# A hybrid decoder layer on eight cores: boundary pairs, new engine lists, and a bound on the outstanding weight loads

## The chip, the cores and the metric

The kernel runs on all 8 cores of one Trainium2 chip as one program. Each core owns 128 prompt rows and one sample row and exchanges nothing with the others. The metric is the device time of the slowest core in microseconds (us); a change counts as faster or slower when it moves the time by more than 2%.

## What is computed

One layer of a decoder with a pooling branch and a differential attention branch, for a prompt of 1024 rows and 8 single-row samples with 512 cached rows. All of it is float32.

```python
h = rms_norm(x, g_mix)
z = h @ w_in                       # u | q | k | v | two gates
pool_out = pool_mixer(u)           # trailing means of 2, 4, 8, 16 rows minus the row, per-group map, scale
A1, A2 = softmax(q1 k1), softmax(q2 k2)      # causal, rotary, 8 heads
o = rms_norm((A1 - lam * A2) @ v) * (1 - lam_init)
merged = sigmoid(g1) * (pool_out @ w_pool_proj) + sigmoid(g2) * (o @ w_attn_proj)
x = x + merged @ w_o
x = x + square(relu(rms_norm(x) @ w_up)) @ w_down
y = rms_norm(x, g_final)
```

D_MODEL is 1024, the hidden width of the MLP 4096. The keys' and values' sample rows come through a page table.

## The kernel before

**Weights as units.** All weights are cut into 129 units of 128 output columns by 1024 inputs (512 KB each; one of 256 KB). A unit is loaded by SyncE into one of 20 slots (`load(j)`), split by ScalarE into a high part `w_hi` (L1070) and by VectorE into a bfloat16 rest `w_lo` = raw - high (L1325). The activations are kept as such pairs too (`h_own`, `ax_hl`, `o_hl`, `m_hl` for the merged rows, `x1_hl`, printed x_hl, and `ff_hl`). A product of a unit is eight hi matmuls (L742: w_hi against both parts, 260 columns) and eight lo matmuls (L752: w_lo against the high part, 130 columns) into one PSUM bank; ScalarE copies the low half out (`low_out`, `pair_low`: L1078, L1169) and VectorE adds the two (L1333, L1343), which frees the bank.

**Order.** TensorE follows ITEMS, the sum of three lists. PHASE1: keys of the four head pairs ("K", and "Kc" p, c for a third of the columns), the pooling inputs "u", the queries "q" and two gates. PHASE2: scores "S" h, transposes of the combined map "T" h, the map times the normed input "AX" p (eight tiles for a pair of heads), the values "V" h and the head's output "O" h, which multiplies V's weight with the AX result (`outputs`), gates between them, then the square sums "osq", a broadcast "qbc" for the sample's queries and "obc". PHASE3: gates 10 to 15, the sample's scores, weights and sums ("scores", "weights", "osum", "odiag"), "grp" (the pooling map), and then the plain units "pool", "attn", "wo", "up", "down". With the two scores "S" the head's softmax follows on VectorE ("mask": maximum; "coef", "comb": the difference of the maps) and ScalarE ("exp").

ScalarE and VectorE each follow a list written out by hand, ACT_ITEMS and DVE_ITEMS: ("split", j) is their half of unit j's split, ("ax", p, i) and ("axs", p, i) take an AX tile out and split it, ("xn", k) is a tile of the normed input, ("ksplit", h) a head's keys, ("sp", g) the product of page g of cached keys with the broadcast query (L1573 and its sum L1574), ("ovar", r) a variance of the outputs. An engine does nothing ahead of its list's order. GpSimd moves keys and queries between partitions, gathers the pages, does the windows of the pooling mixer (`pool_windows`, L1855 to L1862, with a power of the variances, L1837, between them) and the squares of x1.

**Slots.** SLOT gives each unit a slot in the order of TensorE's items; a load waits until the unit that had the slot is done. Seven slots are there in the first phase; two hold the weight of a key pair until its third "Kc". From unit 41 (UP_TO_INV, gate 13) on the regions of the earlier phases are free, and 15 slots serve the rest; the 77 last loads are plain units.

**Boundaries.** "attn" makes the merged rows, "wo" reads all of them; "wo" makes x1, "up" reads all of it. The first unit of "wo" and of "up" waits for each tile or pair of tiles of its input (`simple` with `ready`: s_mlo in twos, s_x1lo one by one), does its eight hi products, and then its eight lo ones. The next unit follows. ("n2",), the square sums of x1, stands behind up 1.

## Time and profile before

| | us |
|---|---|
| runs (three) | 456.88, 460.48, 475.17 |
| median | 460.48 |
| the profiled execution, time | 460.12 |
| its span on the slowest core (core 2) | 458.3 |
| spans of all cores | 448.0 to 458.3 |

The trace is of core 2. Times in its rows are counted from the start of the span. A row of the timeline has the start, the duration, the engine, the line, the operation with output and inputs, and in brackets how long the engine sat idle before it and what ended that. Matmuls overlap each other, so their rate is read from start to start. "Issue" stands where no releaser is seen. A wait for several semaphores is put down to the one that came last by the profile.

### The profile page before, as it was taken

What the parts mean: (1) busy time and instruction counts of PE and PEld (TensorE: products, weight loads), DVE (VectorE), ACT (ScalarE), POOL (GpSimd) and SP (SyncE); (2) the same over time, 40 slices, a digit from 0 to 9 for tenths busy, and PEclk for the clock granted to TensorE, in tenths of its full rate; (3) what the DMA queues carried; (4) which work ended last, traced back from release to release, by engine and by line L of the source; (5) the groups of instructions that cost most, each with busy time, mean ns of one, the idle gap of its engine ahead of it and who ended that gap; (6) DMA issues with size and microseconds to landing.
All of it is one profiled execution on the core that took longest, in us unless ns stands there. A gap on an engine that the chain in (4) does not pass through costs nothing.

```text
span 458.3 us, 8770 instructions; the slowest of 8 cores (448.0 to 458.3 us)
## 1 busy us (share of the span) xinstructions
PE 410.6 (90%) x3494; PEld 360.2 (79%) x3494; DVE 373.6 (82%) x601; ACT 274.9 (60%) x463; POOL 65.4 (14%) x95
## 2 busy tenths in 40 slices
PE   0999999997998579989999888779988999989994
PEld 0888688886876469989899778448987999989994
DVE  2694896677688999889687777968998989979994
ACT  4875341334344959576566333748577889998941
POOL 0001003301230300000000832952011000000000
PEclk9999999998999879999999997989988999999999
DMA  6687318568488902150410678918999999999901
GB/s 182 226 289 205 101 51 224 152 202 231 111 266 260 284 22 94 37 194 1 162 71 19 202 272 241 280 46 238 333 318 340 282 328 334 341 313 317 340 14 46
DMA packets 30760, 91.29 MB, mean 199 GB/s; under 512 B 5120, under 2 KB 9728, under 8 KB 30592
## 3 DMA queue, kind: packets, MB, share of 16 engines
q1 hardware_dynamic: 27296, 80.16, 55.2%
q0 software_dynamic: 3424, 10.59, 7.8%
q8 instruction: 27, 0.44, 0.4%
q14 instruction: 13, 0.11, 0.1%
HBM read 83.81 MB, written 2.19 MB: 188 GB/s over the span
## 4 chain that ended last, share of the span: by engine, by line
PE 27%; issue 24%; DVE 11%; ACT 3%; DMA 2%; POOL 2%; DVEq 0%; POOLq 0%; ACTq 0%
PE ps L742 16%; PE ps L752 8%; DVE w_lo L1325 3%; DMA k_pages<-in_cache_k,page_x 2%; PE ps L938 2%; POOL o_rstd L1837 1%; DVE k_pages L1573 1%; ACT n_hi L1127 1%; POOL k_pages L1889 1%; ACT w_hi L1070 1%; PE ps L1001 1%; DVE prob L1519 1%; DVE o_diag L1627 0%; DVE ax L1556 0%; DVE x_hl L1357 0%
## 5 line engine op out<-in xcount | busy, mean ns | idle before, releaser
L1325 DVE TENSOR_TENSOR w_lo<-w_raw,w_hi 128x1024 bf16<-128x1024 f32 x129 | 151.2, 1218 | 11.7 <-ACT w_hi L1070 11.2
L1070 ACT ACTIVATE w_hi<-w_raw 128x1024 fp32r<-128x1024 f32 x129 | 129.0, 1047 | 40.5 <-DMA w_raw<-in_w_units 40.5
L797 PE MATMUL ps<-x_hi,w_hi 128*128 128x342 f32 x144 | 64.5, 448 | 2.9 <-issue 2.9
L1078 ACT ACTIVATE low<-ps 128x130 f32<-128x130 f32 (+1 forms) x60 | 16.1, 276 | 58.6 <-PE ps L752 58.3
L742 PE MATMUL ps<-h_own,w_hi 128*128 128x260 f32 x288 | 47.1, 309 | 0.7 <-DVE gates L1333 0.7
L799 PE MATMUL ps<-x_hi,w_lo 128*128 128x342 bf16 x144 | 47.6, 331 | 0.0
L798 PE MATMUL ps<-x_lo,w_hi 128*128 128x342 f32 x144 | 46.4, 322 | 0.0
L887 PE MATMUL ps<-weightsT,n_hi 128*128 128x512 f32 (+7 forms) x256 | 44.5, 316 | 0.4 <-DVE ax L1556 0.2
L742 PEld LDWEIGHTS ps<-h_own,w_hi 128*128 128x128 f32 x288 | 39.9, 202 | 4.9 <-issue 4.1
L887 PEld LDWEIGHTS ps<-weightsT,n_hi 128*128 128x128 f32 x256 | 39.5, 189 | 3.8 <-issue 1.2
L742 PE MATMUL ps<-x_hl,w_hi 128*128 128x260 f32 x256 | 40.0, 297 | 1.6 <-DVE x_hl L1357 1.6
L742 PE MATMUL ps<-ff_hl,w_hi 128*128 128x260 f32 x256 | 38.4, 292 | 1.3 <-ACT w_hi L1070 1.3
L742 PEld LDWEIGHTS ps<-x_hl,w_hi 128*128 128x128 f32 x256 | 33.4, 191 | 2.2 <-DVE x_hl L1357 2.0
L742 PEld LDWEIGHTS ps<-ff_hl,w_hi 128*128 128x128 f32 x256 | 32.5, 189 | 1.5 <-issue 1.5
L797 PEld LDWEIGHTS ps<-x_hi,w_hi 128*128 128x128 f32 x144 | 29.4, 204 | 3.1 <-issue 3.0
L799 PEld LDWEIGHTS ps<-x_hi,w_lo 128*128 128x128 bf16 x144 | 14.1, 98 | 17.9 <-issue 1.0
L798 PEld LDWEIGHTS ps<-x_lo,w_hi 128*128 128x128 f32 x144 | 27.7, 193 | 0.0
L752 PE MATMUL ps<-h_own,w_lo 128*128 128x130 bf16 x288 | 23.7, 224 | 2.4 <-DVE w_lo L1325 2.4
L1817 POOL DMA_DIRECT2D k_raw<-k_rot x32 | 15.8, 503 | 61.4 <-DVE k_rot L1455 61.4
L1078 ACT ACTIVATE low<-ps,g_mix 128x256 f32<-128x256 f32 x32 | 14.6, 467 | 15.6 <-PE ps L892 15.5
L892 PE MATMUL ps<-weightsT,n_lo 128*128 128x256 bf16 (+7 forms) x256 | 22.4, 228 | 0.3 <-DVE n_lo L1503 0.3
L1519 DVE CUSTOM_DVE_ANT_0 prob<-ps,mask 128x1024 f32<-128x1024 f32 x16 | 18.9, 1221 | 3.7 <-PE ps L858 3.6
(249 smaller groups left out, 779.0 us busy)
## 6 DMA issues: line engine op xcount, KB each, us to landing
w_raw<-in_w_units SPq DMA_DIRECT2D x128, 512.0 KB, 8.5
x_raw<-in_x_keys_t SPq DMA_DIRECT2D x8, 513.0 KB, 13.8
k_raw<-k_rot POOLq DMA_DIRECT2D x32, 128.2 KB, 5.2
n_raw<-in_x_keys_n SPq DMA_DIRECT2D x8, 512.0 KB, 8.8
x_own<-in_x_own_t SPq DMA_DIRECT2D x1, 1032.0 KB, 17.2
out_u_t<-u_all POOLq DMA_DIRECT2D x1, 576.0 KB, 7.5
out_k_t<-k_own POOLq DMA_DIRECT2D x4, 130.0 KB, 4.4
q_raw<-q_r POOLq DMA_DIRECT2D x8, 65.0 KB, 4.8
```

What stands on the lines that cost most here:

```text
L742: pe.matmul(out, w_hi[s_][:, w], moving(i), start=start and i == 0, stop=False)
L752: mm = pe.matmul(out[:, 0:n], w_lo[s_][:, w], top(moving(i)[:, 0:n]), start=False, stop=stop and i == kts - 1)
L797: pe.matmul(out, w_hi[s_][:, w], x_hi[:, c, kt], start=kt == 0, stop=False)
L798: pe.matmul(out, w_hi[s_][:, w], x_lo[:, c, kt], start=False, stop=False)
L799: mm = pe.matmul(out, w_lo[s_][:, w], top(x_hi[:, c, kt]), start=False, stop=kt == KT - 1)
L887: pe.matmul(out[:, :, RUN * kt:], n_hi[:, kt, d], at_hl[:, :, a0:a1], start=kt == 0, stop=False)
L892: mm = pe.matmul(out[:, 0:2, RUN * kt:], n_lo[:, kt, d], top(at_hl[:, 0:2, a0:a1]), start=False, stop=kt == KT - 1)
L1070: act.activation(w_hi[SLOT[j]][:, 0:n], w_raw[SLOT[j]][:, 0:n], ACT.Copy).then_inc(s_whi, 1)
L1078: act.activation(low_of(u, n), lo_part(u, n), ACT.Copy, scale=scale).then_inc(s_low, 1)
L1325: dve.tensor_tensor(w_lo[s_][:, 0:n], w_raw[s_][:, 0:n], w_hi[s_][:, 0:n].bitcast(F32), ALU.subtract).then_inc(s_wlo, 1)
L1519: dve.tensor_tensor_reduce(prob[:, i % 4], src, mask[:], -SCALE, 3.0e38, ALU.add, ALU.min, nbias[:, i % 4:i % 4 + 1]).then_inc(s_max, 1)
L1817: pool.dma_start(k_raw[dst, 2 * p + hh], k_rot[p][src, x]).then_inc(s_shuf[p], 16)
```

## The change

**Lists.** PHASE1, PHASE2 and PHASE3 are reordered: the third pair's keys ("Kc" 2, 0 and 2, 1) go ahead of u and q 0 and its last third behind q 2; S 4 goes ahead of V 1, S 6 ahead of V 2; V 3, V 5 and several gates are placed between T and O; O 5 goes behind T 7; "scores" goes ahead of gate 11 and gate 14 ahead of "osum". ACT_ITEMS and DVE_ITEMS are written anew, with the same items. The slots follow.

**SyncE.** From unit 41 on, load j waits until load j-4 has landed.

**`outputs`.** The wait for all eight AX tiles of the pair becomes a wait for two tiles at a time, inside the hi products of the first head.

**`boundary_pair`.** The first two units of "wo" and of "up" are interleaved: six hi and six lo products of the first, the same of the second, then the last two of each kind of both. Only the first unit waits for tiles.

**`early`.** bank_free remembers a bank that it has waited for, and product asks for it before it waits ahead.

```diff
@@ lists (the parts that the text speaks of)
-    ("Kc", 2, 1), ("u", 3), ("q", 0), ("q", 1), ("Kc", 2, 2), ("q", 2), ("q", 3), ("q", 4), ("Kc", 3, 0), ("q", 5), ("q", 6),
+PHASE1 = [("K", 0), ("sums",), ("Kc", 1, 0), ("rb",), ("Kc", 1, 1), ("Kc", 1, 2), ("Kc", 2, 0), ("Kc", 2, 1), ("u", 0),
+    ("q", 0), ("u", 1), ("u", 2), ("u", 3), ("q", 1), ("q", 2), ("Kc", 2, 2), ("q", 3), ("Kc", 3, 0), ("q", 4), ("q", 5),
...
+    ("AX", 0), ("V", 0), ("S", 4), ("V", 1), ("T", 2), ("O", 0), ("gate", 6), ("O", 1), ("T", 3), ("gate", 7), ("S", 5),
+    ("AX", 1), ("S", 6), ("V", 2), ("T", 4), ("O", 2), ("V", 3), ("O", 3), ("T", 5), ("gate", 8), ("gate", 9), ("S", 7),
+    ("AX", 2), ("V", 4), ("T", 6), ("V", 5), ("O", 4), ("T", 7), ("O", 5), ("osq", 0), ("qbc",), ("obc", 0), ("AX", 3),
...
@@ ACT_ITEMS
-    ("split", 95), ("split", 96), ("split", 97), ("up", 28), ("up", 29), ("up", 30), ("split", 98), ("split", 99),
-    ("split", 100), ("split", 101), ("split", 102), ("split", 103), ("split", 104), ("up", 31), ("down", 0, 0),
+    ("split", 60), ("attn", 3), ("split", 61), ("attn", 4), ("split", 62), ("attn", 5), ("attn", 6), ("split", 63),
+    ("split", 64), ("attn", 7), ("split", 65), ("wo", 0), ("split", 66), ("split", 67), ("split", 68), ("wo", 1),
...
+    ("split", 97), ("split", 98), ("split", 99), ("split", 100), ("split", 101), ("up", 28), ("up", 29), ("split", 102),
+    ("split", 103), ("up", 30), ("up", 31), ("split", 104), ("down", 0, 0), ("split", 105), ("split", 106), ("split", 107),
@@ DVE_ITEMS
-    ("smax",), ("odg", 1), ("split", 42), ("scoef",), ("split", 43), ("split", 44), ("split", 45), ("split", 46),
-    ("split", 47), ("split", 48), ("split", 49), ("split", 50), ("plhl",), ("gate", 11), ("gate", 12), ("oinv", 1),
+    ("split", 14), ("split", 15), ("rotate", 2, 2), ("split", 16), ("split", 17), ("split", 18), ("split", 19), ("q", 3),
...
+    ("sp", 0), ("ax", 3, 3), ("ax", 3, 4), ("sp", 1), ("axs", 3, 1), ("ax", 3, 5), ("ax", 3, 6), ("sp", 2), ("ax", 3, 7),
+    ("V", 6), ("axs", 3, 2), ("axs", 3, 3), ("V", 7), ("sp", 3), ("O", 6), ("O", 7), ("split", 41), ("split", 42),
+    ("split", 43), ("gate", 10), ("ovar", 1), ("smax",), ("split", 44), ("odg", 1), ("split", 45), ("scoef",), ("split", 46),
+    ("split", 47), ("split", 48), ("gate", 11), ("gate", 12), ("oinv", 1), ("gate", 13), ("gate", 14), ("split", 49),
@@ SyncE, load(j)
+                if j >= UP_TO_INV:
+
+                    sp.wait_ge(s_w[SLOT[j - 4]], 16 * LOADS[j - 4])
@@ TensorE
+                early.add(g)
...
-                        pe.wait_ge(ready, i // per + 1)
+                        pe.wait_ge(ready, base + i // per + 1)
...
+            def boundary_pair(items, moving, ready, per, early_kts):
+
+                js = [UNIT_NO[item] for item in items]
+                for half in (range(early_kts), range(early_kts, KT)):
+                    for item, j in zip(items, js):
+                        s_ = SLOT[j]
+                        out = bank(item, 2 * NT)
+                        if half[0] == 0:
+                            unit_ready(j)
+                            bank_free(item)
+                        for kt in half:
+                            if item == items[0] and kt % per == 0:
+                                pe.wait_ge(ready, kt // per + 1)
+                            pe.matmul(out, w_hi[s_][:, kt * P:(kt + 1) * P], moving(kt), start=kt == 0, stop=False)
+                        if half[0] == 0:
+                            pe.wait_ge(s_wlo, j + 1)
+                        for kt in half:
+                            mm = pe.matmul(out[:, 0:NT], w_lo[s_][:, kt * P:(kt + 1) * P], top(moving(kt)[:, 0:NT]),
+                                           start=False, stop=kt == KT - 1)
+                        if half[-1] == KT - 1:
+                            mm.then_inc(s_use, 1)
...
             def outputs(h):
                 j = UNIT_NO[("V", h)]
-                pe.wait_ge(s_axlo, PAIRS * (h // 2 + 1))
                 bank_free(("O", h))
-                product(("O", h), j, lambda kt: flat2(ax_hl[:, kt, h % 2]), P, KT).then_inc(s_use, 1)
+                product(("O", h), j, lambda kt: flat2(ax_hl[:, kt, h % 2]), P, KT, ready=s_axlo if h % 2 == 0 else None, per=2,
+                        base=PAIRS * (h // 2)).then_inc(s_use, 1)
...
+                elif kind in ("wo", "up") and item[1] < 2:
+                    if item[1] == 0:
+                        pair = (item, (kind, 1))
+                        if kind == "wo":
+                            boundary_pair(pair, lambda kt: flat2(m_hl[:, kt]), s_mlo, 2, KT - 2)
+                        else:
+                            boundary_pair(pair, lambda kt: flat2(x1_hl[:, kt]), s_x1lo, 1, KT - 2)
```

## Rows read from the trace of the kernel before

**Rows 1.** The page, its first part: busy time, share of the span, instructions.
```profile
PE 410.6 (90%) x3494; PEld 360.2 (79%) x3494; DVE 373.6 (82%) x601; ACT 274.9 (60%) x463; POOL 65.4 (14%) x95
```

**Rows 2.** Stretches: length, busy us of PE, PEld, DVE, ACT, POOL, granted clock, DMA share, GB/s.
```profile
110.60:120.00 9.40, 9.35 (x49) 6.97 (x50) 7.48 (x10) 4.40 (x7) 4.46 (x9) 0.82 0.86 248
...
144.00:172.00 28.00, 19.97 (x136) 15.97 (x136) 27.77 (x48) 19.50 (x37) 4.49 (x9) 0.82 0.61 173
...
306.00:319.00 13.00, 11.58 (x99) 10.42 (x99) 11.24 (x28) 10.43 (x22) 3.21 (x2) 0.87 0.62 182
...
356.00:400.00 44.00, 44.00 (x471) 42.62 (x470) 41.01 (x49) 38.93 (x59) 0.00 (x0) 1.00 0.98 320
```

**Rows 3.** Waits of PE: line and releaser, us in total, times, the longest.
```profile
PE ps L858 <- DVE k_lo L1353: 3.9, 1, 3.9
...
PE ps L742 <- issue: 2.8, 1, 2.8
...
PE ps L858 <- DVE nbias L1519: 2.1, 2, 1.1
...
PE ps L912 <- DVE weightsT L1540: 1.3, 1, 1.3
PE ps L742 <- ACT w_hi L1070: 1.3, 1, 1.3
```

**Rows 4.** Timeline of PE at the boundaries wo, up, and in up.
```profile
334.01 0.80 PE L742 MATMUL ps<-m_hl,w_hi 128*128 128x260 f32 x2 [1.85 <-DVE m_hl L1353]
...
337.83 1.21 PE L742 MATMUL ps<-m_hl,w_hi 128*128 128x260 f32 x8
...
349.83 0.65 PE L742 MATMUL ps<-x_hl,w_hi 128*128 128x260 f32 x2 [1.41 <-DVE x_hl L1357]
...
353.32 2.57 PE L1001 MATMUL ps<-sq_own,ones 128*128 128x130 f32 x16
355.64 1.20 PE L742 MATMUL ps<-x_hl,w_hi 128*128 128x260 f32 x8
356.68 0.65 PE L752 MATMUL ps<-x_hl,w_lo 128*128 128x130 bf16 x8
357.13 1.21 PE L742 MATMUL ps<-x_hl,w_hi 128*128 128x260 f32 x8
```

**Rows 5.** Timeline of PE and ACT about the start of ("Kc", 3, 0).
```profile
108.23 1.06 ACT L1070 ACTIVATE w_hi<-w_raw 128x1024 fp32r<-128x1024 f32 x1 [1.65 <-DMA w_raw<-in_w_units]
...
110.65 0.40 PE L797 MATMUL ps<-x_hi,w_hi 128*128 128x342 f32 x1 [2.87 <-issue]
```

**Rows 6.** Timeline of DVE and PE about O 6.
```profile
265.55 1.23 DVE L1573 TENSOR_TENSOR k_pages<-ps,k_pages 128x1024 f32<-128x1024 f32 x1 [2.65 <-DMA k_pages<-in_cache_k,page_x]
...
276.57 2.04 PE L742 MATMUL ps<-ax_hl,w_hi 128*128 128x256 f32 x8 [3.12 <-DVE v_own L1333]
```

**Rows 7.** Timeline of POOL and DVE in the pool mixer.
```profile
289.50 0.74 POOL L1859 TENSOR_TENSOR pooled<-window_b,inv_n 128x128 f32<-128x128 f32 x1
...
293.14 9.00 POOL L1859 TENSOR_TENSOR pooled<-window_a,inv_n 128x128 f32<-128x128 f32 x1
...
293.20 8.62 DVE L1325 TENSOR_TENSOR w_lo<-w_raw,w_hi 128x512 bf16<-128x512 f32 x8
```

**Rows 8.** Timeline of ACT and DVE ahead of ("down", 0, 3).
```profile
406.86 0.37 ACT L1169 ACTIVATE low<-ps 128x260 f32<-128x260 f32 x1
...
410.23 0.70 DVE L1353 TENSOR_TENSOR ff_hl<-ff_s,ff_hl 128x520 fp32r<-128x520 f32 x1 [2.46 <-ACT ff_hl L1184]
```

**Rows 9.** Loads: landing, ACT's wait from 284 us on, SyncE's issues, the last unit.
```profile
DMA to landing us min/median/max: 3.2/8.5/20.1
...
ACT w_hi L1070 <- DMA w_raw<-in_w_units: 2.1, 3, 0.8
...
292.64 135.45 SPq L658 DMA_DIRECT2D w_raw<-in_w_units  x77
...
448.47 1.20 PE L742 MATMUL ps<-ff_hl,w_hi 128*128 128x260 f32 x8
```

166 lines of the change are left out of this document (79 added, 87 removed), and 25 rows, old and new, of tables (ACT_ITEMS, DVE_ITEMS, PHASE2).

## The prediction

> **What bounds the kernel now.** I read the page first. TensorE is busy for 90% of the span and VectorE for 82% [rows 1]. So TensorE is the long pole, and what can be won lies in its idle stretches and in the half-clock stretches behind them. The table of busy time by stretch says which stage has what limit [rows 2]: in 356 to 400 us TensorE is busy throughout at full clock, and nothing is to be had there; in 144 to 172 us TensorE is busy for 19.97 of 28.00 us while VectorE is busy for 27.77, so VectorE sets that stretch; 110.6 to 120 us runs at a granted clock of 0.82. The waits of TensorE, summed by releaser, give the list of gaps [rows 3], and the timeline places them. Full rate is read in the up units: a unit of eight hi and eight lo products starts every 1.49 us, a hi product taking 0.13 and a lo one 0.056 (start to start, eight of each) [rows 4].
>
> The profiled execution has a span of 458.3 us and a time of 460.1, so 1.8 us lie around it; the median of the runs is 460.48. I sum against the span and take the difference off the median.
>
> **1. The first list (K, u, q).** Before ("Kc", 3, 0) TensorE stood for 2.87 us: ScalarE's split of the second K weight began at 108.23, after 1.65 us of waiting for its load, which had its slot only when ("Kc", 2, 2) was done [rows 5]. Then part of the next 9.4 us ran at half clock: 0.18 of them at an 0.82 mean is 1.7 us lost [rows 2]. In the new list the two K weights take the slots of u1 and u2, free some 10 us before use, so this wait goes: 2.9 + 1.7 = 4.6 us. But loads for q5, q6, q7 now wait for the end of ("Kc", 2, 2) and q3, and both side lists put split 19 ahead of ("q", 3). VectorE, coming late to free the two PSUM banks that q and gates share, makes q5 and q6 wait about 2 us. Net -2.6. The following stretch belongs to VectorE [rows 2]; its new list starts the first mask about as much earlier and has two 1.2 us steps (one n_lo, one split) fewer before the first AX, but ScalarE's last ("xn", 7) is later. I take -3.5 at the end of AX 0, bounds 0 (VectorE gives nothing back) and -7 (all of its 3.9 us k_lo wait goes too [rows 3]).
>
> **2. The middle list.** S 4 and S 6 move ahead of V, S 5 gets two units before it, and O 5 now lies between the last transposes and qbc. Of the waits on the score reader (2.1 in two) about one, and the 1.3 us before qbc [rows 3], get 1.5 us units as cover: -2.0, bounds 0 and -3.
>
> **3. From AX 3 to grp.** O 6 stood 3.12 us and then ran at half clock, because VectorE had waited for the key pages until 265.55, did two page products (1.23 us, and as long again for the sums: 2.4) and only then the last AX steps [rows 6]. outputs() now waits for two tiles at a time: six hi products, 6 x 0.13 = 0.8 us, can go before the last wait. Against it, the new VectorE list puts the third page product (2.4 us) ahead of ("ax", 3, 7), and pages are asked for a unit (1.5 us) later because O 5 stands before osq 0. I count O 7 as ending 1.0 us later. Next comes the pool mixer: TensorE waited 2.8 us for it (the "issue" wait [rows 3]), since one GpSimd step of 128x128 took 9.00 us, while VectorE ran eight splits back to back in 8.62 us [rows 7]. The same step shows 0.74 us four microseconds earlier [rows 7]. The new list has three splits there, then gates that wait for other engines. So about 5 x 1.08 = 5.4 us come off GpSimd's chain; its o_power step starts 1.8 us later (three splits ahead of ("ovar", 1)), and it ends 3.6 us sooner. So TensorE, 1.0 us later, becomes the limit there: grp starts 2.8 - 1.0 = 1.8 us sooner. With no gap the half clock behind it goes too (0.87 granted in 306 to 319 [rows 2], 0.13 x 13 = 1.7, of which I take 1.5). Sum -3.3, taken as -3.0; bounds -6 (O 6's half clock goes as well) and +3 (the page products come 3 us late and nothing else helps).
>
> The Trainium skill (SBUF — State Buffer, "SBUF: two separate sides") says that VectorE and GpSimd share a port pair as an exclusive lock, and that whoever starts first has it for the whole instruction. The trace agrees that one blocks the other, but the 9.00 us show GpSimd losing to the whole burst rather than to one instruction; by that wording it would have waited for one split of some 1.1 us, something else would have made the 9.00, and the 3.0 us of this part would not be won: the sum would be -8.5 and the time 452.
>
> **4. The boundary pairs.** Before, wo 0 did six hi products, waited 1.85, resumed at 334.01, and wo 2 began at 337.83: 3.82 us for what is 2 x 0.13 + 8 x 0.056 + 1.49 = 2.2 at full rate [rows 4]. Now six hi and six lo products of both units, 12 x 0.186 = 2.2 us, precede the last wait instead of 0.78, and only 4 x 0.186 = 0.75 us follow it. ScalarE's new list has two splits before ("attn", 7), which makes the last merged tiles some 0.9 us later. New end 334.01 + 0.9 + 0.75 = 335.7: -2.2 at full clock, -1.4 at half; I take -2.0. For up: 349.83 + 0.75 = 350.6 against 353.32 [rows 4]: -2.7 or -2.0; I take -2.5. Both second units' weights are split long before, and their banks are free. The set that keeps a bank's wait from being emitted twice costs nothing.
>
> **5. Unit ("down", 0, 3).** It stood 1.3 us [rows 3]. The row names a weight, but what came last was ff_hl: ScalarE took up the low part of up 30 at 406.86, behind seven splits, and VectorE's ff_hl ran from 410.23 to 410.93 [rows 8]. The new list has two splits there: -1.0.
>
> **6. Given back.** In 356 to 400 us VectorE is busy 41.01 of 44.00 and ScalarE 38.93 [rows 2]. The boundary stalls were when they caught up with splits. If TensorE comes 4.5 us sooner, some bank is freed late: +1.0, bounds 0 and +4.5 (all of it). For small waits of the new lists that no row can show I add +1.5, bounds 0 and +3.
>
> **7. SyncE's wait.** From unit 41 on, load j waits until load j-4 has landed. Behind it on SyncE stand later weight loads and the x1 load, nothing else; ScalarE waits for them. In 356 to 400 us the DMA share is 0.98 at 320 GB/s, so a 512 KB load costs 1.6 us and four outstanding would each land in about 6.5 us, against 8.5 in the median with 3.2 as the least [rows 2, 9]. A new load is asked for with three, 4.8 us of work, still queued, so the queues don't run dry. ScalarE waited for loads only 2.1 us after 284 us [rows 9]. I cost it at nothing; bounds 0 and the rival below. A gain is excluded, because nothing waits for a load there.
>
> The end behind the last unit is not touched. Sum: -3.5 - 2.0 - 3.0 - 2.0 - 2.5 - 1.0 + 1.0 + 1.5 = -11.5 us: span 446.8, time 460.5 - 11.5 = 449.0.
>
> **Rivals.**
> *GpSimd's 9 us step stays* (452, 8%). It is slow for another reason than the burst of splits, and the wait and half clock at grp stay: 449.0 + 3.0. For it: eight splits in 8.62 us took no longer than usual, so they show no conflict [rows 7]. Against: the step's length is the burst's length. This is where the rule quoted from the Trainium skill (SBUF — State Buffer, "SBUF: two separate sides") would lead.
> *Only the pairs work* (455, 19%). The early gains are lost in VectorE's stretch and at the page products; 4.5 + 1.0 of parts 4 and 5 stay: 460.5 - 5.5. For it: 27.77 of 28 us, and the page wait [rows 2, 6]. Against: the cure of a 2.87 us slot wait is plain.
> *The reordered lists cost what the pairs save* (460, 13%). VectorE and ScalarE can't follow in the up stage. For it: 41.01 of 44.00 us. Against: the new VectorE list has made fewer splits by up 1 (67, not 72), so it asks less of it early.
> *Loads become the limit* (472, 10%). If the 8.5 us to landing come from outside the core's own queue, they stay with four outstanding: a load then takes 8.5 / 4 = 2.1 us. The last 77 were asked for over 135.45 us from 292.64, 1.76 each [rows 9]; the extra 0.37 us x 77 is 28 us. The last one now lands at some 428.1 + 8.5 = 436.6 and is used at 448.47, which less the two splits (2.3 us) leaves 9.6 us of slack, or 5 when the pairs have brought the end forward. 449 + 28 - 5 = 472. It decides from about 7.3 us to landing with four outstanding (4 x (1.76 + 5 / 77)); below that TensorE sees nothing. Against it: 3.2 us for a load alone.
> *More than forecast* (441 to 445, 5%): O 6's half clock goes and nothing is given back.
> The forecast has 45%, with its own range 445 to 453.
>
> **Numbers.** 2% of 460.5 is 9.2 us, about what a measurement of this kernel can tell from no change. Of the forecast's 45 some 38 lie below 451.3; with the 5 of the best case and 2 of the rival with 452: faster 0.45. Within 2%: 7 + 6 + 19 + 11 = 0.43. Slower: the load rival and a bad end of the list rival, 0.12. The range for 8 in 10 is 442 to 461: it leaves out the load rival and the ends.
>
> **What would show it.** In the new profile: no wait of 2.9 before ("Kc", 3, 0); a 128x128 GpSimd step of at most 4 us; no wait before grp; after the wo and up waits 0.75 us to the next unit, and full clock in 335 to 356; O 6 waiting as long as before or longer; landing near 6.5 us in the last half with the DMA share unchanged. I am wrong if w_hi waits for loads appear after 330 us, if the pair units still run at half clock, or if new waits of over 1.5 us stand in 115 to 125 us.

## The result, and the profile after

| | before | changed |
|---|---|---|
| runs of the first comparison, us | 456.88, 458.34, 460.48, 475.17 | 465.11, 466.07, 467.05, 487.57 |
| median, us | 459.41 | 466.56 |
| ratio | | 1.0187 (95% interval 1.0129 to 1.0245) |
| again (`changed_again`), cores at full clock, us | 456.36, 457.65 | 457.29, 458.37, 459.66 |

The forecast was 449.0 in a range of 442 to 461. The changed kernel is no faster. The first comparison put it at 466.6, outside that range; against the 2% its interval decides nothing. The number can't be understood without the chip's clock: in all its executions there, some cores ran part of the time at a granted clock of 0.81, as cores do under either kernel in some executions, so most of the 7.2 us between the medians is not the change's own. The profiled execution shows it. First the cores' spans and clocks, then core 4 in stretches (length, busy us of PE, PEld, DVE, ACT, POOL, granted clock, DMA share, GB/s):

```profile
core 2: 456.8 us, clock 0.972
core 3: 453.2 us, clock 0.972
core 4: 463.3 us, clock 0.916
...
core 6: 462.8 us, clock 0.909
```

```profile
0.00:20.00 20.00, 8.29 (x44) 6.89 (x45) 8.97 (x9) 12.10 (x13) 0.52 (x8) 1.00 0.65 215
20.00:160.00 140.00, 136.15 (x878) 110.82 (x875) 101.36 (x164) 55.61 (x89) 22.37 (x41) 0.81 0.58 170
160.00:185.00 25.00, 17.23 (x117) 14.40 (x117) 21.84 (x40) 19.09 (x35) 2.57 (x6) 0.71 0.56 160
185.00:340.00 155.00, 144.74 (x1279) 126.86 (x1278) 130.58 (x240) 97.13 (x191) 30.41 (x33) 0.99 0.51 169
```

0.81 lies between the two levels of 0.5 (1.2 GHz, called half clock below) and 1.0 (2.4 GHz, full clock), and it holds on TensorE while it is busy for 136 of 140 us; the four cores of the other die have 0.97 or 0.98 over the same stretch. The Trainium skill (TensorE: Matmul & The Clock Gate, "Seeing it yourself") tells of a peak-current limiter that takes a whole die to 13/16, 81.2%, once three of its cores run dense matmuls. The figure agrees. The condition does not: here all four cores of the other die were as busy (126.11 to 128.26 of 140 us) without it, and in `new_mended` cores 2 and 3 had 0.82 and 0.81 in 20 to 160 us while cores 0 and 1 of the same die had 0.96 and 0.98. So from here on I read core 2 of the changed kernel, which has none of it, and compare kernels by the spans of cores whose mean clock is above 0.95, averaged over all executions of the kernel. By that measure the kernel before has 451.5, 451.8, 451.6, 451.4 and 452.5 us in the five groups of runs, and the changed kernel 453.0 in the first comparison and 453.1 in the second (each to about 0.7): in the second it is 1.3 us longer than the kernel before on the same chip (451.8), to about 0.8, where 11.5 less were forecast.

**Where the time went.** The ends of TensorE's units, averaged over the cores at full clock in one profile each (before: all eight; changed: the eight of `changed_again`), give the lengths of the stages:

| stage | before | changed | forecast | measured |
|---|---|---|---|---|
| to the end of gate 2 | 141.7 | 143.3 | | +1.6 |
| to the end of AX 0 | 42.0 | 43.1 | -3.5 with the row above | +1.1 |
| to O 5 | 64.5 | 64.2 | -2.0 | -0.3 |
| to O 7 | 28.8 | 30.8 | +1.0 | +2.0 |
| to grp | 26.1 | 22.2 | -4.0 with the row below | -3.9 |
| to attn 7 | 23.5 | 22.9 | | -0.6 |
| to wo 2 | 7.7 | 7.8 | -2.0 | +0.1 |
| to wo 7 | 7.5 | 7.6 | | +0.1 |
| to up 2 | 10.0 | 10.9 | -2.5 | +0.9 |
| to down 7 | 92.8 | 92.9 | -1.0 | +0.1 |

With the 2.5 given back that the forecast set against these, its sum was -11.5; the measured one is +1.1. One profile of eight cores gives a whole length to about 1 us, and a single stage more closely.

The rows of the changed kernel that answer to [rows 2], core 2, with the columns as above:

```profile
110.60:120.00 9.40, 7.34 (x53) 5.67 (x52) 5.21 (x6) 4.39 (x6) 4.11 (x9) 1.00 1.00 290
...
120.00:126.00 6.00, 5.60 (x41) 5.20 (x42) 4.49 (x9) 2.57 (x4) 0.00 (x0) 0.72 0.59 204
...
144.00:172.00 28.00, 17.81 (x133) 14.66 (x132) 26.81 (x45) 20.53 (x37) 4.47 (x9) 0.88 0.63 176
306.00:319.00 13.00, 11.23 (x114) 10.35 (x114) 11.26 (x24) 12.00 (x24) 2.29 (x2) 1.00 0.83 263
356.00:400.00 44.00, 44.00 (x466) 42.18 (x466) 42.47 (x50) 37.96 (x56) 0.00 (x0) 1.00 0.95 306
```

On this core the half clock of [rows 2] is gone from 110.6 to 120 and from 306 to 319. The first has only moved: 120 to 126 us, right behind a new wait, have 0.72. Over the eight cores, in the same profiles as the table, TensorE fell to half clock between 60 us and gate 2 on two cores before (0 and 2) and falls on three now; between grp and attn 7 it fell on all eight before and falls on one now. And VectorE, busy for 7.48 us in 110.6 to 120 before, is busy for 5.21 now. The waits of TensorE, answering to [rows 3], show what took the place of the old ones:

```profile
PE ps L756 <- DVE w_lo L1358: 4.7, 1, 4.7
PE ps L884 <- DVE nbias L1552: 2.9, 2, 1.7
PE ps L884 <- issue: 2.6, 1, 2.6
PE ps L746 <- DVE q_r L1366: 2.5, 2, 2.1
PE ps L851 <- DVE x_hl L1390: 1.9, 2, 1.2
...
PE ps L746 <- DVE u_all L1522: 1.2, 1, 1.2
```

The 3.9 us for k_lo are gone, and there are 4.7 for w_lo, where 2.4 stood before, in the same stretch from gate 2 to AX 0. The 2.9 before ("Kc", 3, 0) are gone, and there are 2.1 before q 5 and 1.2 before u 2. All the new ones name VectorE.

The first list, answering to [rows 5]: the timeline of ScalarE, VectorE and TensorE.

```profile
110.02 0.42 ACT L1138 ACTIVATE k_own<-k_rot 128x256 f32<-128x256 f32 x1 [7.82 <-DVE k_rot L1488]
...
111.51 1.22 DVE L1358 TENSOR_TENSOR w_lo<-w_raw,w_hi 128x1024 bf16<-128x1024 f32 x1 [1.53 <-ACT w_hi L1103]
...
118.46 1.22 DVE L1358 TENSOR_TENSOR w_lo<-w_raw,w_hi 128x1024 bf16<-128x1024 f32 x1 [1.79 <-ACT w_hi L1103]
...
120.03 1.47 PE L746 MATMUL ps<-h_own,w_hi 128*128 128x260 f32 x8 [2.10 <-DVE q_r L1366]
```

ScalarE stands for 7.82 us in kout 2, which copies the rotated keys out, with four splits behind it in its list. Before, kout 2 stood behind these splits and did not wait. VectorE, whose splits follow ScalarE's, stands in its turn, and TensorE waits for VectorE.

The pool mixer, answering to [rows 7]:

```profile
288.16 4.08 POOL L1888 TENSOR_TENSOR window_b<-window_a 128x783 f32<-128x783 f32 x1
...
297.03 1.32 POOL L1892 TENSOR_TENSOR pooled<-window_a,inv_n 128x128 f32<-128x128 f32 x1
...
304.95 0.39 PE L746 MATMUL ps<-pooled_hl,w_hi 128*128 128x260 f32 x1
```

The step of 9.00 us takes 1.32, and grp starts without a wait. But GpSimd still loses time beside splits: the longest step is now one of 4.08 us that took 1.48 before. From the start of o_rstd (the power of the variances) to its last step GpSimd takes 14.8 us in place of 18.8, so 4.0 us came off its chain, where 5.4 were forecast.

The up boundary, answering to [rows 4]:

```profile
345.51 1.42 DVE L1358 TENSOR_TENSOR w_lo<-w_raw,w_hi 128x1024 bf16<-128x1024 f32 x1
...
346.85 0.60 DVE L1390 SCALAR_TENSOR_TENSOR x_hl<-x,g_mlp,x_hl 128x130 fp32r<-128x130 f32 x2
347.24 0.85 PE L851 MATMUL ps<-x_hl,w_hi 128*128 128x260 f32 x2 [1.22 <-DVE x_hl L1390]
347.38 0.41 DVE L1799 TENSOR_TENSOR x<-ps,x 128x260 f32<-128x260 f32 x1
...
350.61 0.78 PE L851 MATMUL ps<-x_hl,w_hi 128*128 128x260 f32 x2
351.19 0.44 PE L855 MATMUL ps<-x_hl,w_lo 128*128 128x130 bf16 x2
351.39 0.78 PE L851 MATMUL ps<-x_hl,w_hi 128*128 128x260 f32 x2
```

TensorE stands for 1.22 us ahead of its third pair of tiles, with all the products that were to fill the wait still behind it, and at half clock afterwards: two hi products take 0.78 us and two lo products 0.44, where the same form takes 0.48 and 0.29 at full clock (`pairs_split66`, core 0). VectorE makes the tiles it waits for behind a split of 1.42 us. That split is split 66, the weight of the pair's second unit, up 1: VectorE's new list has it between wo 5 and wo 6, so it is not made long before, as part 4 assumed.

SyncE's wait, answering to [rows 9], for all loads from 284 us on:

```profile
DMA to landing us min/median/max: 3.3/6.3/10.1
```

```profile
SPq L658 <- DMA w_raw<-in_w_units: 91.0, 68, 3.6
```

It bites in 68 of its 88 loads, and a load lands in 6.3 us in place of 9.1 over the same stretch before (the 8.5 of [rows 9] is the median of all loads).

### The profile page after: what moved, and what is told of

Its sections match the earlier page's. It is cut to its first block, busy times and chain, and to the rows that moved or that the text cites. A ratio compares the mean times of both kernels' runs of the same rounds, so it can differ in the third digit from the quotient of the medians.

```text
span 463.3 us, 8842 instructions; the slowest of 8 cores (453.0 to 463.3 us)
## 1 busy us (share of the span) xinstructions
PE 421.6 (91%) x3494; PEld 368.9 (80%) x3494; DVE 372.9 (80%) x601; ACT 275.0 (59%) x463; POOL 60.0 (13%) x95
## 4 chain that ended last, share of the span: by engine, by line
PE 47%; issue 25%; DVE 14%; DMA 9%; ACT 2%; POOL 1%; SPq 0%; DVEq 0%; POOLq 0%; ACTq 0%
PE ps L746 15%; PE ps L756 7%; DVE w_lo L1358 7%; PE ps L803 5%; PE ps L801 5%; PE ps L802 5%; DMA w_raw<-in_w_units 4%; PE ps L774 2%; PE ps L778 2%; DMA x_raw<-in_x_keys_t 2%; PE ps L781 2%; DMA n_raw<-in_x_keys_n 2%; PE ps L964 2%; DMA k_pages<-in_cache_k,page_x 1%; PE ps L851 1%
## 5 line engine op out<-in xcount | busy, mean ns | idle before, releaser
L801 PE MATMUL ps<-x_hi,w_hi 128*128 128x342 f32 x144 | 69.7, 484 | 0.0
L803 PE MATMUL ps<-x_hi,w_lo 128*128 128x342 bf16 x144 | 51.6, 358 | 0.0
L802 PE MATMUL ps<-x_lo,w_hi 128*128 128x342 f32 x144 | 49.9, 346 | 0.0
L746 PE MATMUL ps<-x_hl,w_hi 128*128 128x260 f32 x240 | 36.1, 292 | 0.0
L801 PEld LDWEIGHTS ps<-x_hi,w_hi 128*128 128x128 f32 x144 | 33.3, 231 | 0.1
L802 PEld LDWEIGHTS ps<-x_lo,w_hi 128*128 128x128 f32 x144 | 31.7, 220 | 0.0
L746 PEld LDWEIGHTS ps<-x_hl,w_hi 128*128 128x128 f32 x240 | 30.5, 188 | 0.0
L756 PE MATMUL ps<-h_own,w_lo 128*128 128x130 bf16 x288 | 24.9, 232 | 4.7 <-DVE w_lo L1358 4.7
L756 PEld LDWEIGHTS ps<-h_own,w_lo 128*128 128x128 bf16 x288 | 18.2, 102 | 6.7 <-DVE w_lo L1358 5.0
## 6 DMA issues: line engine op xcount, KB each, us to landing
x_raw<-in_x_keys_t SPq DMA_DIRECT2D x8, 513.0 KB, 12.8
```

What stands on the lines that cost most here:

```text
L746: pe.matmul(out, w_hi[s_][:, w], moving(i), start=start and i == 0, stop=False)
L756: mm = pe.matmul(out[:, 0:n], w_lo[s_][:, w], top(moving(i)[:, 0:n]), start=False, stop=stop and i == kts - 1)
L801: pe.matmul(out, w_hi[s_][:, w], x_hi[:, c, kt], start=kt == 0, stop=False)
L802: pe.matmul(out, w_hi[s_][:, w], x_lo[:, c, kt], start=False, stop=False)
L803: mm = pe.matmul(out, w_lo[s_][:, w], top(x_hi[:, c, kt]), start=False, stop=kt == KT - 1)
```

## The experiments

The measure of each is the mean span of the cores at full clock, with its standard error, against that of the kernel before on the same chip. Where there were enough runs with all cores at full clock, the ratio of the times stands beside it.

**1. The changed kernel again.** No edit.

> The changed kernel, once more and unaltered, beside the others. In its first profile four cores had a granted clock of 0.81 from 21 to 181 us and spans of 457 to 463, and four had none of it and spans of 453 to 457. The kernel without SyncE's wait took 460.0 us here. Theory: that clock is no work of the change (mean clocks of 0.92 on two cores appeared in three of the 28 runs of the kernel before as well, at 468 to 472 us), so most runs now lie at 459.5 to 461 with clocks of 0.96 to 0.98. Rival: SyncE's wait or the denser first phase brings it about, and runs of 465 to 467 are the rule again.

457.29, 458.37 and 459.66 with all cores at full clock, against 456.36 and 457.65 of the kernel before, which had a mean clock of 0.84 to 0.92 on some cores in five of its seven executions here, the changed kernel in one of four. So that clock comes with either kernel, and the first theory holds. What sets it off is open: nothing here was made to tell.

**2. SyncE's wait.** Added alone to the kernel before, and taken alone from the changed one:

```diff
+                if j >= UP_TO_INV:
+                    sp.wait_ge(s_w[SLOT[j - 4]], 16 * LOADS[j - 4])
```

> The kernel before with SyncE's wait for load j-4 from unit 41 on, and nothing else. My part 7 said nothing: 460 within 1. The rival that loads become the limit says 472 or more with waits of w_hi after 330 us. Between them: if the bound delays the splits at the boundaries, up 2 ends 1 to 3 us later and the time is 462 to 463.

> The changed kernel without SyncE's wait for load j-4; all else as changed. In the changed kernel's profile the wait held SyncE 91 us in 68 loads, but TensorE waited only 0.8 us for w_hi on core 2, so the theory that the wait costs nothing expects the same time as the changed kernel, 466 us within 1.5, and the same stage ends (up 2 at 352 to 356 us on cores at full clock). The rival that bounded loads make ScalarE and VectorE late at the up boundary (up 0 ended 7.8 us after wo 7 instead of 4.0) expects that gap to fall back to 4 us and the time by 3 us or more. As for the granted clock of 0.81 that four cores of the changed kernel showed from 21 to 181 us: it lies ahead of the first load that the wait touches, so it should be as frequent here.

`wait_only`: 451.8 (0.4) against 451.5 (0.2), ratio 1.0009 (0.998 to 1.0039). `new_no_wait`: 452.8 (0.4), ratio 1.0036 (0.9998 to 1.0074), its median 460.0. The wait costs nothing that can be measured, in either kernel. The landing fell as computed (6.4 us in the median on core 5 of `wait_only`, against 9.1 on core 2 before, from 284 us on), and nobody was waiting for it.

**3. The lists alone.** The kernel before with the three PHASE lists and both engine lists of the changed one.

> The kernel before with the new lists alone (PHASE1 to PHASE3, ACT_ITEMS, DVE_ITEMS): old outputs, no boundary pairs, no wait on SyncE. Theory: the lists are what keeps the forecast gain away. On cores at full clock gate 2 then ends 1 to 3 us later than before, O 7 some 3 us later, gate 15 some 2 us sooner, and the last unit within 2 us of before; and if the 0.81 clock of 21 to 181 us comes from the new first list, cores with a mean clock near 0.91 appear and the time is 464 to 467. Rival: the lists gain what was forecast (8.5 us, 452) and the pairs or the wait lose it.

456.1 (0.5) against 451.5, ratio 1.0094 (1.0064 to 1.0123): the lists cost 4.6 us. None of its seven executions showed the 0.81, so nothing says that the lists bring it, but the kernel before showed it there in only 5 of 28. At wo they lengthen attn 7 to wo 2 from 7.7 to 10.7 us in the mean, and all eight cores fall to half clock in it, against four before. O 5 to O 7 takes 30.8 us with the old `outputs`, as in the changed kernel with the new: `outputs` gained nothing there.

**4. The first list alone,** up to gate 2, and then with two steps of ScalarE put elsewhere:

```diff
-    ("kout", 1), ("kout", 2), ("split", 16), ("split", 17), ("split", 18), ("split", 19),
+    ("kout", 1), ("split", 16), ("split", 17), ("split", 18), ("split", 19), ("kout", 2),
...
-    ("xn", 1), ("qsplit",), ("gate", 1), ("xn", 2), ("ksmp", 0),
+    ("xn", 1), ("gate", 1), ("xn", 2), ("qsplit",), ("ksmp", 0),
```

> The kernel before with the new order up to gate 2 alone (PHASE1 and both engine lists up to that gate), everything behind it as before. My part 1 said 3.5 us sooner at the end of AX 0. The theory from the traces: the 2.87 us wait before the third page of keys has only moved, to u 2 or u 3 (2.0 to 2.2 us behind a split of VectorE whose load came late) and to q 5 and q 6 (1 to 2 us), so gate 2 ends 1 us later than before and AX 0 up to 2 us later, and the time is 459 to 461. Rival: the loss at AX 0 comes from the order behind gate 2 (S 1 before gate 3): then this kernel ends AX 0 at the time of before or sooner and takes 455 to 458.

> The kernel with the new first list alone (461.1 to 462.4 us) with two steps of ScalarE moved: kout 2 behind splits 16 to 19, not ahead of them, and qsplit behind gate 1 and xn 2. In that kernel ScalarE stood 7.8 us in kout 2 for the rotated keys and 8.1 us in qsplit for the queries, and VectorE, which splits after ScalarE, stood 1.5 us for split 16 and 4.4 us for n_hi behind it. Theory: these two steps are what costs VectorE its lead; AX 0 then ends 2 to 3 us sooner than in that kernel and the time is 459. Rival: the loss comes from TensorE's own stand of 2.2 us before u 2 or u 3 and from the slots; then nothing changes at AX 0 and the time stays at 461.5.

> The new first list with only kout 2 moved behind splits 16 to 19 on ScalarE (qsplit stays). Both moves together took the mean core span from 455.7 to 453.0 (before: 451.5). If kout 2 is the larger part, as the 7.8 us stand of ScalarE suggests, the mean core span is 453.5 and the time 460.5; if qsplit ahead of xn 2 is, with its 4.4 us of VectorE behind n_hi, it is 455 and 461.5.

`first_list`: 455.7 (0.5) against 451.8 (0.5): the first list alone costs some 4 us, nearly what all lists cost. `first_act`: 453.0 (0.4) against 451.6 (0.2), ratio 1.0056 (1.0026 to 1.0085): the two moves give 2.7 of the 4 back. `first_kout`: 454.8 (0.8) against 451.4 (0.6), so kout 2 is worth about 1 us and qsplit about 1.7, the smaller and the larger the other way round than I expected, at errors that leave it open which is larger. ScalarE's waits in 90 to 172 us on core 3, of `first_list`:

```profile
ACT q_smp L1114 <- DMA q_raw<-q_r: 8.1, 1, 8.1
ACT k_own L1108 <- DVE k_rot L1458: 7.8, 1, 7.8
```

and of `first_act`, where the second is gone:

```profile
ACT w_hi L1073 <- DMA w_raw<-in_w_units: 13.2, 8, 6.6
ACT n_hi L1130 <- DMA n_raw<-in_x_keys_n: 6.9, 3, 3.9
...
ACT q_smp L1114 <- DMA q_raw<-q_r: 1.4, 1, 1.4
```

In the kernel before, ScalarE on core 3 waited 5.6 us for q_raw and not at all for k_rot. ScalarE's 15.9 us in two steps that nobody needed yet become waits for the loads themselves; VectorE's wait for n_hi on this core falls from 4.9 to 1.4 us, and the stretch from gate 2 to AX 0 from 43.4 to 41.0, a microsecond under before. The end of gate 2 stays 2.3 us late (144.0), and so AX 0 still ends 1.4 us later than before. TensorE's waits from 50 us to gate 2 sum to 4.1 us in the mean of the eight cores, against 2.4 before. What causes them was not taken apart, so that part of the loss stays open.

**5. The last list alone,** from O 7 on.

> The old lists up to O 7 and the new ones from there on (PHASE3 and both engine lists), without pairs, outputs or wait. With all new lists and no pairs, wo 2 ended 10.7 us after attn 7 against 7.6 before, and gate 13 to grp took 13.6 us against 15.3. Theory: GpSimd's short step brings grp 1.5 to 2 us sooner and ScalarE's two splits ahead of attn 7, with loads that come late, cost 3 us at wo; the time is 459 to 461, and with the 3.5 us of the first list this makes the 462.3 of all lists. Rival: the back lists are a gain by themselves (456) and the middle one costs as much as the first.

452.8 (0.4) against 451.6, ratio 1.0046 (1.0015 to 1.0077). O 7 to grp is 1.0 us shorter (25.1 against 26.1), attn 7 to wo 2 3.1 longer, wo 7 to up 2 0.7 shorter. As expected, the gain at grp is real and more than lost at wo.

**6. The pairs alone,** and then with their second unit's low weight made in time:

```diff
-    ("wo", 5), ("wo", 6), ("split", 65), ("wo", 7), ("split", 66),
+    ("split", 65), ("wo", 5), ("wo", 6), ("split", 66), ("wo", 7),
```

> The kernel before with the boundary pairs alone (and the set that remembers a bank): old lists, old outputs, no wait on SyncE. My forecast for this part was 4.5 us: 456. If the pairs do in the old lists what they did in the changed kernel (wo 2 half a us to 2 us sooner, the up boundary no better), the time is 458 to 460. No core should show a mean clock near 0.91 if that came from the lists; if it comes by chance, or from the pairs, some will.

> The kernel with the pairs alone, with VectorE's splits of units 65 and 66 moved ahead of the last two x1 tile pairs (split 65 ahead of wo 5, split 66 between wo 6 and wo 7). With the pairs alone TensorE stood 1.67 us in the up pair for the low weight of up 1, since split 66 stood behind wo 7 on VectorE, and up 2 ended 10.3 us after wo 7 (10.0 before). If that wait and the half clock behind it are all that spoiled the up pair, up 2 now ends 7.5 to 8.5 us after wo 7 and the time is 2 us under that of the pairs alone: 456.5. If the pair itself gains nothing at up, it stays at 10 us and 458.7.

`pairs_only`: 451.4 (0.4) against 451.5, ratio 0.9998 (0.9969 to 1.0027). `pairs_split66`: 450.5 (0.6) against 451.8 (0.5), its times at full clock 455.4 and 456.8. At wo the pair does what was forecast in both, 5.5 us in place of 7.7. But 0.8 us of it are gone by wo 7 (wo 2 to wo 7 takes 8.3 us in place of 7.5). At up the pair does not do it: 10.3 and 9.6 us against 10.0. The wait for the low weight of up 1 is gone in the second, but VectorE now makes split 66 ahead of the last x1 tiles, and TensorE waits for them (1.22 us on core 0).

**7. The burst broken up,** in the old lists, on VectorE (ScalarE's list to match):

```diff
-    ("split", 43), ("split", 44), ("split", 45), ("split", 46), ("split", 47), ("split", 48), ("split", 49),
-    ("split", 50), ("plhl",), ("gate", 11), ("gate", 12), ("oinv", 1), ("gate", 13), ("gate", 14),
+    ("split", 43), ("split", 44), ("gate", 11), ("split", 45), ("gate", 12), ("oinv", 1), ("split", 46), ("gate", 13),
+    ("split", 47), ("split", 48), ("plhl",), ("split", 49), ("gate", 14), ("split", 50),
```

> The kernel before with VectorE's eight splits ahead of plhl broken up: gates 11, 12, 13 and oinv 1 between splits 43 to 48, splits 49 and 50 behind plhl; on ScalarE gates 12 and 13 between splits 47 to 49. Nothing else. Theory of part 3: GpSimd's step of 9.00 us under the burst falls to 4 us or less, TensorE's wait of 2.8 us before grp goes, and pool 0 ends 2 to 4 us sooner counted from gate 13: 456. Rival: the step is slow for another reason and stays at 9 us, time unchanged.

450.4 (0.6) against 451.8 (0.5); times of 455.9 to 457.4. GpSimd's two longest steps on core 0:

```profile
288.62 3.52 POOL L1861 TENSOR_TENSOR pooled<-window_a,inv_n 128x128 f32<-128x128 f32 x1
292.37 4.23 POOL L1863 TENSOR_TENSOR pooled<-pooled,u_all 128x128 f32<-128x128 f32 x1
```

The step of 9.00 us is 3.52, so the burst is what made it long. But the split of its time changed more than the sum: the step behind it, 0.46 us before, now takes 4.23 beside the next splits, and from window_a to the last step GpSimd takes 11.0 us in place of 12.8. Gate 13 to grp falls from 15.3 to 13.5, and 1.1 of it comes back by attn 7 (24.6 against 23.5), where TensorE waits 2.69 us for ScalarE's o_sq on core 0 (0.58 before); seven of eight cores still fall to half clock there (all eight before). The net gain is 0.7 us.

The Trainium skill (SBUF — State Buffer, "SBUF: two separate sides") says that GpSimd and a VectorE operation with two inputs in SBUF exclude each other and that the first to start has the ports for its whole instruction. That they exclude each other the trace shows, and both ways: in the kernel before VectorE's o_diag step takes 2.00 us at 287.98, right behind the start of a GpSimd step of 1.48 us at 287.94, and 0.68 us at 254.14, where no such step runs. The length it does not bear out where splits follow each other, since GpSimd lost to the whole burst of 8.62 us, and here to three splits with a step of 0.27 us among them.

**8. All that gained, together, and VectorE relieved.** `all_three` is the old lists with the edits of 6 and 7 and the new `outputs`. In the other two VectorE does half of each split of units 59 to 66, and the low products of these units are taken twice from that half, so they leave out the other half of the rest:

```diff
-                n = width(UNITS[j])
+                n = width(UNITS[j]) // 2 if 59 <= j <= 66 else width(UNITS[j])
```

> The old lists with what won apart: the boundary pairs with splits 65 and 66 moved ahead, the broken bursts ahead of grp, and the changed outputs that waits for two tiles at a time. The runs of the parts at full clock were 455.4 and 456.8 (pairs with split 66) and 455.9 to 457.4 (short bursts), each some 2 us under before. If the gains lie on different stretches of the same path they add: 453.5, and 0.5 less with outputs: 453. If the second gain is given back in the up stage, where VectorE is the busier engine (41 of 44 us), 455 to 456.

> The kernel all_three, but VectorE splits only half of each of the units 59 to 66 (512 columns, eight times 0.6 us less, 4.6 us in all) and TensorE takes the low products of these units twice from that half: part of the computation is changed, the instructions of TensorE are not. In all_three the pairs brought wo 2 forward by 2.1 us but up 2 by little, and VectorE was busy for 15.4 of the 16 us from attn 7 to up 2 on core 1 of the kernel with the moved split 66. Theory: VectorE, not TensorE, sets the x1 tiles, so the time from wo 7 to up 2 (9.6 us) falls to 8 or less and the core spans by 2 us or more against all_three (450.1 in the mean). Rival: the length is the chain after the last wo product; then 9.6 stays.

> The kernel before with the same halving of VectorE's splits of units 59 to 66 (low products of these units taken twice from one half; part of the computation is changed), without the pairs. Theory as above: the wo and up boundaries of the kernel before hang on VectorE in part, so up 2 comes 1 to 2 us sooner after attn 7 (25.1 us before), and the gain of the pairs (this kernel against half_splits_all, attn 7 to up 2) is 3 to 4 us, near the 4.5 of my forecast, where it is 1.7 with full splits. Rival: the same 1.7 us.

`all_three`: 450.1 (0.4) against 451.6 (0.2), 1.4 less, no more than either part alone (1.3 and 1.4), and the time, which is that of the slowest of eight cores, is the same: 0.9993 (0.9965 to 1.0022). `half_splits_all`: 447.5 (0.5) against 451.4 (0.6), wo 7 to up 2 at 8.2 us in place of the 9.6 of `all_three`. `half_splits_before`: 451.0 (0.5) against 451.4 (0.6), wo 7 to up 2 at 8.4 in place of 10.0. So 4.6 us less work of VectorE make the up boundary 1.4 to 1.6 us shorter, pair or no pair; how much of that is VectorE's own and how much the clock's stands below the table of the stages. That the pair would then gain 3 to 4 us was wrong: from attn 7 to up 2 it gains 2.4 (23.6 less 21.2), 2.2 of them at wo.

**9. The changed kernel mended.** `new_mended` has both moves of ScalarE's first list and ScalarE's splits 70 to 73 behind wo 7; `mended_twice` puts the splits between attn 3 and up back near the old places; `mended_no_pairs` is the same without pairs. None has SyncE's wait.

```diff
-    ("split", 60), ("attn", 3), ("split", 61), ("attn", 4), ("split", 62), ("attn", 5), ("attn", 6), ("split", 63),
-    ("split", 64), ("attn", 7), ("split", 65), ("wo", 0), ("split", 66), ("split", 67), ("split", 68), ("wo", 1),
+    ("split", 60), ("attn", 3), ("attn", 4), ("attn", 5), ("attn", 6), ("attn", 7), ("split", 61), ("wo", 0),
+    ("split", 62), ("split", 63), ("split", 64), ("split", 65), ("wo", 1), ("split", 66), ("split", 67),
```

> The changed kernel without SyncE's wait, with both moves of ScalarE (kout 2, qsplit) and with ScalarE's splits 70 to 73 behind wo 7 and 69 ahead of wo 2 (there they stood ahead of wo 2 and wo 6 and waited 0.3 to 0.8 us each for their loads). The unmended kernel took 459.7 at a mean core span of 452.9. Theory: AX 0 comes 2 us sooner, and up 2 follows wo 7 after 9.5 us, not 10.5: mean core span 450, time 457, as good as all_three or better. Rival: what is won in the first phase is lost by the wait for the key pages, and the time stays at 459.

> The kernel new_mended (mean span of its cores at full clock 450.6; before 451.5) with ScalarE's splits between attn and up put back near the old places: 58 to 60 ahead of attn 3, 61 behind attn 7, 62 to 65 behind wo 0, 66 and 67 ahead of wo 2, 68 ahead of wo 4, 69 to 72 behind wo 7; on VectorE splits 68 and 69 ahead of up 0. There, ScalarE had stood 0.5 to 0.9 us for the load of each of splits 62 to 65 ahead of the merged tiles, m_hl came late (TensorE stood 1.8 and 1.5 us on core 5) and wo 2 ended 8.6 us after attn 7, with the pair, where the old lists with the pair need 5.5. Theory: a list that asks for a split before its load has landed makes the boundary late; so wo 2 ends 5.5 to 6.5 us after attn 7, up 2 some 8.5 us after wo 7, mean core span 447 to 448.5, time 454 to 455, faster than both kernels. Rival: VectorE's work up to wo 7 is the same wherever it stands, so what is won at wo is lost at up (10 us), and the span stays at 450.5.

> The same kernel with wo and up as single units, not pairs. If the pairs gain as forecast once the lists suit them, this one is 4 us longer (mean core span 451.5 to 452.5); if their gain at up is taken by VectorE's split of the second unit, as in the old lists, it is 2 us longer, all of it at wo.

`new_mended`: 450.6 (0.8) against 451.4 (0.6), and 2.2 under the unmended kernel, which ran on another chip. Its ScalarE, core 5, between attn 3 and wo:

```profile
322.41 1.06 ACT L1101 ACTIVATE w_hi<-w_raw 128x1024 fp32r<-128x1024 f32 x1 [0.93 <-DMA w_raw<-in_w_units]
...
324.14 1.06 ACT L1101 ACTIVATE w_hi<-w_raw 128x1024 fp32r<-128x1024 f32 x1 [0.67 <-DMA w_raw<-in_w_units]
...
330.53 0.51 PE L849 MATMUL ps<-m_hl,w_hi 128*128 128x260 f32 x2 [1.84 <-DVE m_hl L1384]
```

`mended_twice`: 452.9 (0.4) against 452.5 (0.2), ratio 0.9998 (0.9967 to 1.0029; three times of 462.7 to 463.5 with all cores at full clock are not in it). `mended_no_pairs`: 454.5 (0.4), ratio 1.0045 (1.0023 to 1.0067). As the rival said, the span did not fall. The wo boundary became 6.5 us, as the theory said, but up took 9.9 again, and TensorE then stood 1.8 us for a low weight further on, so that up 2 to down 7 took 95.0. No version was found that beats both kernels.

The stages behind attn 7, in us, for all that has been said of them:

| kernel | to wo 2 | to wo 7 | to up 2 | to down 7 | sum |
|---|---|---|---|---|---|
| before | 7.7 | 7.5 | 10.0 | 92.8 | 118.0 |
| pairs_only | 5.5 | 8.3 | 10.3 | 92.8 | 116.9 |
| pairs_split66 | 5.5 | 8.3 | 9.6 | 92.8 | 116.2 |
| all_three | 5.5 | 8.3 | 9.6 | 92.8 | 116.2 |
| half_splits_before | 7.7 | 7.5 | 8.4 | 92.8 | 116.4 |
| half_splits_all | 5.5 | 7.5 | 8.2 | 92.8 | 114.0 |
| lists_only | 10.7 | 7.5 | 9.7 | 92.9 | 120.8 |
| new_no_wait | 7.8 | 7.6 | 10.5 | 92.9 | 118.8 |
| new_mended | 8.6 | 7.5 | 8.4 | 94.7 | 119.2 |
| mended_twice | 6.5 | 7.5 | 9.9 | 95.0 | 118.9 |
| mended_no_pairs | 10.0 | 7.5 | 9.5 | 93.9 | 120.9 |

With the new lists the sum is 118.8 to 119.2 with pairs and 120.8 to 120.9 without, however the splits are placed. With the old ones it is 116.2 to 118.0. Only the pair with work taken from VectorE leaves this band (114.0).

These means mix two lengths, which the single cores show. In the kernel before, cores that keep full clock take 6.9 us from attn 7 to wo 2 and 8.8 from wo 7 to up 2; cores that fall to half clock there take 8.4 (four of eight) and 10.3 (six of eight). Wo 7 to up 2 on core 2 and on core 6:

```profile
347.05:357.34 10.29, 8.67 (x66) 7.92 (x65) 9.79 (x14) 8.91 (x13) 0.77 (x2) 0.83 0.99 350
```

```profile
339.85:348.66 8.81, 7.10 (x66) 6.40 (x65) 8.30 (x13) 7.33 (x11) 0.76 (x2) 1.00 1.00 368
```

At full clock the kernel before thus takes 6.9 + 7.5 + 8.8 = 23.2 us from attn 7 to up 2, and `pairs_split66` takes 5.5 + 8.3 + 9.3 = 23.1. So the overlap of the pair gains nothing there; what it gains in the mean is half clock spared (no core at wo, two of eight at up). With VectorE's splits halved no core falls to half clock at up, and the sum at full clock is 22.8 without the pair and 21.2 with it: only then does the overlap itself gain, 1.6 us. Of the 1.6 us that the halved splits took off the up boundary without the pair, 0.4 are there at full clock too (8.8 less 8.4), and the rest is half clock; with the pair 1.1 are there at full clock (9.3 less 8.2).

## Why the prediction was wrong

**Part 1 is the step that failed first and most.** It said -3.5 at the end of AX 0; it was +2.7, outside its own bounds of 0 and -7, and the first list alone costs 3.9 us where all lists cost 4.6. I saw the 2.87 us wait go, and it went. I also named the new wait of 2 us at q 5 and q 6, and it came (2.10 and 0.36), with half clock behind it, which I had not priced. The 4.6 us that were to be won were read from the slowest core alone: over the eight cores of the same profile the old wait is 2.1 us in the mean (1.3 to 3.0), and only two of them fell to half clock there. What I missed is the order of ScalarE's list: kout 2 and qsplit wait for things that come late (7.8 and 9.0 us on core 2, where the kernel before waited 0 and 4.7), and every split and every n_hi behind them waits too, and VectorE behind those. I had written that the stretch behind gate 2 belongs to VectorE, and then counted VectorE's steps there in place of asking who would make it stand. Moving the two steps gave back 2.7 of the 3.9 us. The rest, which lies ahead of gate 2, stays open.

**Part 2** said -2.0 and gave -0.3. The waits that it counted did go: in the changed kernel the 1.02 us for the score reader at 197.50 and the 1.34 before qbc have no counterpart (what TensorE still waits for the score reader, 2.9 us, lies ahead of the end of AX 0). But O 5 to O 7, where the second stood, became 2.0 us longer. The middle list was not run alone, so why the stages kept the time is open.

**Part 3's mechanism was right, and its sizes were not.** GpSimd's long step went with the burst, 4.0 us came off its chain where 5.4 were forecast, the wait before grp and the half clock behind it went (on seven of eight cores), O 6 waited as before (1.58, 1.19 and 0.36 against 3.12 in one), and O 5 to O 7 took 2.0 us longer, not 1.0, with half clock in it on seven cores of eight against four. From AX 3 to attn 7 I make it -2.5 (2.0 - 3.9 - 0.6) for a forecast of -3.0. The experiment with the burst alone shows what made the step long; it kept the half clock, though, and by itself was worth 0.7 us by attn 7.

**Part 4 was right at wo for the pair, and wrong for the rest.** The pair gains 2.2 us at wo in the old lists (7.7 less 5.5), 2.9 in the new (10.7 less 7.8) and 3.5 in the mended (10.0 less 6.5), though from attn 7 to down 7 it comes to 1.1 in the first (1.8 with split 66 moved), and to 2.0 in the last two. The sum took 2.0 + 2.5 for it. ScalarE's new list cost 3.0 us there without the pair, where I had allowed 0.9 for two splits: ScalarE also stood for the loads of these splits, and the half clock came on top. At up I wrote that both second units' weights are split long before, and did not look at VectorE's list, where split 66 stands between wo 5 and wo 6; and I took the moment of the last x1 tile from the trace of before and let only TensorE's work follow. That moment is VectorE's. It makes the tiles after the low weight that the pair's second unit needs, and it has little slack there: in 144 to 172 us I had seen that it was the limit, in 356 to 400 I had read 41 of 44 us, and 330 to 356, where the pairs lie and where it was busy for 23.24 of 26.00 us, I did not read. The forecast of -2.5 became +0.9 with the new lists and +0.3 to -0.4 with the old. The lines of core 2 from which both terms were read had half clock at both boundaries; cores without it took 1.5 us less at each, and there the pair had that much less to win. Besides, `boundary_pair` waits for its tiles in order, so the products that should fill the wait stand behind the wait for the third pair of tiles.

**Part 5** said -1.0: the wait of 1.3 at ("down", 0, 3) fell to 0.8, which the stage does not show. **Part 6** set 2.5 us against the gains for bank waits and small waits; the losses named above were larger, and lay elsewhere. **Part 7 was right:** 6.5 us to landing forecast, 6.3 measured, no cost. The rival that loads become the limit did not come.

Of the rivals the third, that the reordered lists cost what the pairs save (460), is what happened, though by ScalarE's order in the first phase more than by the up stage. The 466 of the first comparison lay outside the range and outside every case near it; that is the granted clock of 0.81, and no rival had it. The times at full clock, 457.3 to 459.7, do lie in the range of 442 to 461, but that is its width: it reached up to no change at all, and the sum of 11.5 us gained was not there.

## What to carry to other kernels

Before crediting the removal of a wait, take the list of the engine that comes two steps before (here ScalarE, then VectorE, then TensorE) and look for a step that waits long for something not yet needed: all that is behind it in the list is late by as much. Where the input tiles of a boundary come from an engine that is busy nearly all the time (VectorE, 23.24 of 26.00 us), overlapping TensorE's work around it gained nothing at full clock until that engine had less to do. Read a wait, and the half clock behind it, on every core and not on the slowest alone: a mean over cores can move because fewer of them fell to half clock. And on eight cores look at each core's clock before believing a difference: most of the 7.2 us of the first comparison were not the kernel's.

## What was not expected of the hardware

TensorE can be granted 0.81 while it is fully busy, on two or four cores of a die together, in some executions and not in others. In the profile it began 21 to 23 us into the program and ended at 181 to 182 on all four cores, though TensorE went on being busy (144.74 of the 155 us from 185 on, at 0.99), and these cores' median span is 461.6 us against 454.4 on the other die. And a GpSimd step of 0.74 us can take 9.00 beside a burst of VectorE splits. With small operations between the same splits it takes 3.52, and the step behind it, of 0.46 us, takes 4.23. The splits of the burst take no longer for it (8.62 us for eight), but a VectorE step that begins just behind a GpSimd step does (o_diag, 2.00 us against 0.68).
